# The pair stages of a fused transformer kernel: two heads' scores side by side, turned neighbour values, masks on triangular tiles, gates in one product

## Chip, cores and metric

One core of one Trainium2 chip runs the whole program in one launch. The metric is device microseconds from the first to the last instruction and what lies around them; lower is better. Everything is float32.

## What is computed

The reference runs two transformer stacks one after the other on 256 latent and 256 context tokens of width 1024. The change touches only the second stack's two layers (numbered 2 and 3), and of these only the token mixers:

```python
def mlstm_group(q, k, v, o, gates, ..., b_gate, norm_g, cos, sin, need_ctx):   # 8 heads of 64
    ...                                   # gates -> log_i, log_f, forward and backward
    hx_f, hc_f = direction(False, i_fw, f_fw, ic_fw, fc_fw)    # causal scan: context, then latent tokens
    hx_b, hc_b = direction(True, i_bw, f_bw, ic_bw, fc_bw)     # the same, reversed
    y = head_layernorm(hx_f + hx_b, norm_g) * sigmoid(o)

def neighborhood_attention(q, k, v, qc, kc, vc, rpb, rows, need_ctx):          # 8 other heads of 64
    s = concatenate([q @ k_local + bias (masked), q @ k_context])
    p = softmax(s);  y = p @ [v_local; v_context]

y = concatenate([y_m, y_n]);  x = x + g1 * (y @ w_out)
```

The kernel computes the scan without chunks: for a head and a direction, the weight of key s for query t is exp(a[s] - max + mask), where a is a row over keys and the max a column over queries. The scores are multiplied by these weights, summed for the divisor, divided, and the two directions added; the result is the matrix that multiplies the values. Layer 2 does this for all 512 tokens (4 tiles of 128 queries; latent queries see 512 keys, context queries the 256 context keys), layer 3 for the 256 latent queries only (2 tiles).

## The kernel before

The program is one long list of phases (`PLAN`), and each engine has its own function that walks this list; engines meet at semaphores, and each engine runs its instructions in the order written. Weights stream from HBM through a ring of 8 units of 512 KB by the SP queue. For layers 2 and 3 the phases are norm1, `gates`, `pairs`, `mix2` (the output product), norm2 and the MLP.

`gates` (line 1123): TensorE makes the 2 x 32 gate rows of the input and of the forget gates in two runs of 8 products over 512 tokens, each with 64 weight columns, both into partitions 0 to 63 of two PSUM banks (line 1130), then the values of both mixers (line 1145). ScalarE and VectorE turn the gates into the row a (`g_a`, partitions 0 to 63 of one arena slot: head h of direction d is one partition) and the columns `gcol`.

`pairs` (TensorE from line 1185, ScalarE from 1587, VectorE from 2152, GpSimd's queue from 594): four iterations, one for each pair of heads. An iteration has two halves. In the **first half** the scan's n = 0 to `per`-1 runs (`per` is 8 in layer 2, 4 in layer 3; head e = n // tiles, tile t = n % tiles): a score product on 64 rows (`score`, line 1206), VectorE's log weights (`log_weights`, line 2174: row a plus column plus a full mask, two instructions), ScalarE's exponential (line 1631), VectorE's `weighted` (lines 2187 to 2197: product with the scores and sum, divisor, sum of the two directions), four or two transposes (line 1215), ScalarE's copy (1625), the value product (1224) and the copy into `tok` (1653). Between them TensorE runs the 16 projections of the neighbour mixer of this pair (`neighbour_products`, line 1154). In the **second half** the neighbour attention runs over the same n: score, bias and maximum on VectorE (2208, 2209: `maxes`), exponential on ScalarE (1638: `exps`), transposes, copy, value product, and VectorE's division into `tokn` (2217: `outs`); between them TensorE runs the 24 projections of the next pair's scan (`mlstm_products`, line 1154; rotation at 1169), in the last iteration parts of the output product (857). VectorE's `rope(i + 1)` and the next pair's first log weights stand late in this half (n = 6 in layer 2, n = 3 in layer 3).

GpSimd only issues transfers (lines 594 to 619). For pair i it waits in this order: for the scan projections of pair i-1, then loads the weights `pair_m`; for the neighbour projections of pair i-1 (`na_acc`, which end with the first half of iteration i-1), then loads `pair_n` and after it, by `arow` (line 605), the four rows a of pair i, head 0 forward and backward, then head 1 forward and backward: each one partition of `g_a` copied to 128 partitions, 256 KB. Then it waits for the end of iteration i-1 and loads the bias. VectorE may use a head's rows when both have landed (`pm_arow[e]`).

Of the kernel before, what the change touches and what calls it, by code (L numbers as in the profile page):

```python
# [76 lines left out]
EARLY_TILES, NEXT_TILES, LAST_TILES = (6, 7, 1), (2, 3), (0, 5, 4)  # L77
# [135 lines left out]
def build(nc, stream, head_w, pair_m, pair_n, na_bias, sg_w, masks, consts, params, xT, ctxT, ctx2T, outT):  # L213
    units = TOTAL["unit"]
    with ExitStack() as ctx:
# [37 lines left out]
        qkraw = sb("qkraw", [P, 2, TOK])  # L253
# [17 lines left out]
        maskt = carve(2, 4, TOK)  # L271
        nabias = carve(2, 2, LAT)
        osig = carve(TOK)
        arow11 = carve(TOK)
        tokn = carve(4, P)
        tok = sb("tok", [P, 4, P])
        arow3 = sb("arow3", [P, 3, TOK])
        arows = ((arow3[:, 0, :], arow3[:, 1, :]), (arow3[:, 2, :], arow11))
# [132 lines left out]
        pm_logw = sem("pm_logw")  # L411
# [19 lines left out]
        na_o = sem("na_o")  # L431
        na_fm = sem("na_fm")
# [103 lines left out]

        def h_wait(eng, ph, c):
# [36 lines left out]
        def _(pool):  # L574
            pool.dma_start(sgw[:, :], sg_w[0]).then_inc(sgw_in, 16)
            for ph in PLAN:
# [13 lines left out]
                if ph.kind == "gates" and ph.layer == 2:  # L590

                    pool.wait_ge(gate_mm, 1)
                    pool.dma_start(maskt[:, :, :, :], masks).then_inc(masks_in, 16)
                if ph.kind == "pairs":
                    Q0 = ph.at.pair
                    N0, per = ph.at.pairtile, 2 * ph.tiles
                    pool.wait_ge(gate_mm, 2 * ph.at.gates)
# [26 lines left out]
        def _(pe):  # L624
# [498 lines left out]
            def gates(ph):  # L1123

                s = unit_in(ph.at.unit, 0)
                for e in range(2):
                    for k in range(DC):
                        if e == 0:
                            xn_in(ph, k)
                        m = pe.matmul(PS[0:64, e, :], ring[:, s, k * P + 64 * e:k * P + 64 * e + 64], xn[:, k, :],  # L1130
                                      start=k == 0, stop=k == DC - 1)
                        if e == 0 and k == 0:
                            m.then_inc(weights_used, 1)
                    if k:
                        m.then_inc(gate_mm, 1)
# [52 lines left out]
            def pairs(ph):  # L1188
# [11 lines left out]
                def score(i, n, qk, free, ready):  # L1200
                    e, t = n // tiles, n % tiles
                    keys = 0 if t < 2 else LAT
                    if n >= 2:
                        pe.wait_ge(free, i * per + (N0 + n - 1))
                    r = slice(64 * e, 64 * e + 64)
                    pe.matmul(PS[:, 6 + n % 2, keys:TOK], qk[r, 0, t * P:(t + 1) * P], qk[r, 1, keys:TOK],  # L1206
                              start=True, stop=True).then_inc(ready, 1)

                def turned(i, n, made, copied, turned_):
                    k0 = 0 if n % tiles < 2 else 2  # L1210
# [3 lines left out]
                    for k in range(k0, 4):  # L1214
# [3 lines left out]
                def value(i, n, mixer, copied, left, pv):  # L1218
                    e, k0 = n // tiles, 0 if n % tiles < 2 else 2
                    if n >= 1:  # L1220
                        pe.wait_ge(left, i * per + (N0 + n))
                    pe.wait_ge(copied, i * per + (N0 + n + 1))
                    for k in range(k0, 4):
                        m = pe.matmul(PS[:, 1, 0:HD], probsT[:, n % 2, k * P:(k + 1) * P],  # L1224
                                      vall[:, mixer, k, bass.ds(i * P + e * HD, HD)], start=k == k0, stop=k == 3)
                    m.then_inc(pv, 1)

                def turn_tok(src, bank, sem_):
                    for t in range(tiles):
                        m = pe.transpose(PS[:, bank, t * P:(t + 1) * P], src[:, t, :], ident)  # L1230
                    m.then_inc(sem_, 1)

                def iteration(i, last):

                    pe.wait_ge(pm_rope, i + (Q0 + 1))
                    step = 2 * DC // per
                    score(i, 0, qkraw, pm_p, pm_score)
                    for n in range(per):
                        if n + 1 < per:
                            score(i, n + 1, qkraw, pm_p, pm_score)  # L1240
                        neighbour_products(ph, i, n * step, n * step + step // 2)
                        if n == 0:
                            pe.wait_ge(pair_done, i + (Q0 + CREDIT))
                        turned(i, n, pm_p, pm_pT, pm_turned)
                        neighbour_products(ph, i, n * step + step // 2, (n + 1) * step)
                        value(i, n, 0, pm_pT, pm_o, pm_pv)

                    step = 3 * DC // per
# [3 lines left out]
                    def early(slot):  # L1252

                        each = -(-len(rows) // (2 * per - 4))
                        for k, m_ in rows[slot * each:(slot + 1) * each]:
# [5 lines left out]
                    score(i, 0, qkna, na_exp, na_score)  # L1261
                    for n in range(per):
                        if n + 1 < per:
                            score(i, n + 1, qkna, na_exp, na_score)
                        if last:
                            early(2 * n)
                        else:
                            mlstm_products(ph, i + 1, n * step, n * step + step // 2)
                        turned(i, n, na_exp, na_pT, na_turned)
                        if last:  # L1270
                            early(2 * n + 1)
                        else:
                            mlstm_products(ph, i + 1, n * step + step // 2, (n + 1) * step)
                        if n == 0:
                            pe.wait_ge(pm_o, i * per + (N0 + per))
                        value(i, n, 1, na_pT, na_o, na_pv)
                        if n == 1:
                            pe.wait_ge(pm_normed, i + (Q0 + 1))
                            turn_tok(tok, 4, pm_fm)
# [3 lines left out]
                    pe.wait_ge(na_o, i * per + (N0 + per))  # L1283
                    turn_tok(tokn, 0, na_fm)
# [5 lines left out]
                with pe.Fori(0, HP - 1) as i:  # L1290
                    iteration(i, False)
                iteration(HP - 1, True)
# [21 lines left out]
        def _(act):  # L1314
# [258 lines left out]
            def gates(ph):  # L1573

                G = ph.at.gates
                act.wait_ge(gate_mm, 2 * G + 2)
                o, _ = COLS[("b_gate", ph.layer)]
                link(act.activation(g_soft, PS[0:64, 1, :], ACT.Abs, bias=par[0:64, o + 1:o + 2]))
# [7 lines left out]
            def pairs(ph):  # L1586
# [33 lines left out]
                def transposed(i, n, turned_, pv, sem_):  # L1620
                    k = 0 if n % tiles < 2 else LAT
                    act.wait_ge(turned_, i * per + (N0 + n + 1))
                    if n >= 2:
                        act.wait_ge(pv, i * per + (N0 + n - 1))
                    act.activation(probsT[:, n % 2, k:TOK], PS[:, 0, k:TOK], ACT.Copy).then_inc(sem_, 1)

                def weigh(i, n):
                    k = 0 if n % tiles < 2 else LAT
                    w = (wt0, qkn)[n % 2]
# [883 lines left out]
```

## Time and profile before

| | us |
|---|---|
| median of three runs (lowest, highest) | 3619.14 (3617.6, 3629.02) |
| the profiled execution, whole | 3622.91 |
| its span, first to last instruction | 3621.2 |
| four iterations of layer 2's pairs, from the first score to the last iteration's second half | 2287.1 to 2538.7 |
| the same of layer 3 | 3123.95 to 3335.7 |

The profile is of one execution. Its page gives each engine's busy share, the chain of work that ended last and the costliest groups of instructions; other views list instructions in order of time (merged where they follow one another), who waited for whom, transfers with their time from issue to landing, and the busy time of each engine in chosen stretches. TensorE is PE, its weight loads PEld, VectorE DVE, ScalarE ACT, GpSimd POOL. A float32 product is recorded as two MATMULs.

### The profile page before, as it was taken

What the parts mean: (1) busy time and instruction counts of PE and PEld (TensorE: products, weight loads), DVE (VectorE), ACT (ScalarE), POOL (GpSimd) and SP (SyncE); (2) the same over time, 40 slices, a digit from 0 to 9 for tenths busy, and PEclk for the clock granted to TensorE, in tenths of its full rate; (3) what the DMA queues carried; (4) which work ended last, traced back from release to release, by engine and by line L of the source; (5) the groups of instructions that cost most, each with busy time, mean ns of one, the idle gap of its engine ahead of it and who ended that gap; (6) DMA issues with size and microseconds to landing.
All of it is one profiled execution on the core that took longest, in us unless ns stands there. A gap on an engine that the chain in (4) does not pass through costs nothing.

```text
span 3621.2 us, 43427 instructions
## 1 busy us (share of the span) xinstructions
PE 3478.5 (96%) x16116; PEld 2581.9 (71%) x16116; DVE 1420.2 (39%) x3403; ACT 653.6 (18%) x1290; POOL 41.1 (1%) x80
## 2 busy tenths in 40 slices
PE   7999999989999999999999999999999999978999
PEld 4888855555888878887657884445488885555788
DVE  3444523333444554454341002466255453354100
ACT  2000022531000020001351002343210002233100
POOL 0000000000000000000000000000000000000000
PEclk8999999989999999999999999999999999988999
DMA  5443231543222232224374448464132224574443
GB/s 222 163 159 138 88 111 62 204 148 122 82 93 82 88 123 88 88 88 142 130 296 157 151 151 176 49 72 29 54 121 90 85 88 128 82 75 35 169 153 108
DMA packets 114634, 424.28 MB, mean 117 GB/s; under 512 B 12864, under 2 KB 16064, under 8 KB 112320
## 3 DMA queue, kind: packets, MB, share of 16 engines
q1 hardware_dynamic: 104256, 376.49, 30.0%
q0 software_dynamic: 7872, 42.73, 10.2%
q10 hardware_dynamic: 2368, 3.10, 0.2%
q8 instruction: 101, 1.65, 0.2%
q14 instruction: 37, 0.30, 0.0%
HBM read 412.83 MB, written 1.05 MB: 114 GB/s over the span
## 4 chain that ended last, share of the span: by engine, by line
PE 87%; DMA 5%; DVE 3%; ACT 2%; issue 2%; SPq 0%; POOL 0%; DVEq 0%; ACTq 0%
PE PS L784 27%; PE PS L836 16%; PE PS L717 12%; PE PS L897 7%; PE PS L1154 5%; DMA mix<-arena 3%; PE PS L1145 3%; PE PS L857 2%; PE PS L639 2%; DMA ring<-stream 2%; PE PS L987 2%; PE PS L1224 1%; PE PS L1206 1%; PE PS L700 1%; PE PS L1069 1%
## 5 line engine op out<-in xcount | busy, mean ns | idle before, releaser
L717 PE MATMUL PS<-xn,ring 128*128 128x256 f32 (+1 forms) x1664 | 423.7, 416 | 4.1 <-DMA ring<-stream 2.9
L717 PEld LDWEIGHTS PS<-xn,ring 128*128 128x128 f32 x1664 | 315.8, 191 | 106.1 <-issue 64.2
L784 PE MATMUL PS<-xn,ring 128*128 128x256 f32 x1312 | 302.2, 384 | 6.4 <-DMA ring<-stream 4.3
L784 PEld LDWEIGHTS PS<-xn,ring 128*128 128x128 f32 x1312 | 249.2, 192 | 59.5 <-issue 19.1
L1154 PE MATMUL PS<-xn,arena 128*128 128x512 f32 (+1 forms) x640 | 284.0, 566 | 6.6 <-ACT mix L1600 5.2
L897 PE MATMUL PS<-arena,ring 128*128 (+2 forms) x1120 | 274.2, 408 | 1.6 <-DVE arena L1773 1.6
L897 PEld LDWEIGHTS PS<-arena,ring 128*128 128x128 f32 x1120 | 214.9, 192 | 60.0 <-issue 34.0
L836 PE MATMUL PS<-xn,ring 128*128 128x256 f32 x752 | 223.7, 379 | 0.0
L836 PE MATMUL PS<-arena,ring 128*128 128x256 f32 x784 | 202.1, 380 | 0.3
L836 PE MATMUL PS<-xn 128*128 128x256 f32 x752 | 193.0, 379 | 0.0
L1154 PEld LDWEIGHTS PS<-xn,arena 128*128 128x128 f32 x640 | 115.1, 201 | 98.4 <-issue 85.6
L1391 ACT ACTIVATE arena<-PS 128x256 f32<-128x256 f32 x82 | 31.0, 382 | 815.8 <-PE PS L784 815.8
L836 PEld LDWEIGHTS PS<-arena,ring 128*128 128x128 f32 x784 | 148.0, 190 | 24.3 <-issue 4.7
L639 PE MATMUL PS<-ring,cond 128*32 128x512 f32 x960 | 143.2, 611 | 17.6 <-ACT cond L1329 10.5
L784 PE MATMUL PS<-xn,wt 128*128 128x256 f32 x656 | 154.5, 379 | 4.0 <-ACT xn L1375 4.0
L836 PEld LDWEIGHTS PS<-xn,ring 128*128 128x128 f32 x752 | 142.9, 190 | 19.4
L836 PEld LDWEIGHTS PS<-xn 128*128 128x128 f32 x752 | 142.9, 190 | 19.4
L784 PE MATMUL PS<-xn,probs 128*128 128x256 f32 x656 | 155.4, 380 | 0.0
L784 PE MATMUL PS<-qkt,ring 128*128 128x256 f32 x656 | 155.0, 379 | 0.0
L784 PE MATMUL PS<-qkn,probsT 128*128 128x256 f32 x656 | 155.0, 379 | 0.0
L784 PE MATMUL PS<-qkraw,ring 128*128 128x256 f32 x656 | 154.3, 379 | 0.0
L1831 DVE TENSOR_TENSOR sa<-PS,arena 128x256 f32<-128x256 f32 x66 | 28.0, 425 | 297.4 <-PE PS L784 297.4
(264 smaller groups left out, 4503.8 us busy)
## 6 DMA issues: line engine op xcount, KB each, us to landing
ring<-stream SPq DMA_DIRECT2D x716, 512.0 KB, 3.4
arena<-pair_m POOLq DMA_DIRECT2D x8, 1536.0 KB, 7.2
arena<-pair_n POOLq DMA_DIRECT2D x8, 1024.0 KB, 5.3
arow<-arena POOLq DMA_DIRECT2D x24, 256.0 KB, 21.3
mix<-head_w POOLq DMA_DIRECT2D x16, 320.0 KB, 3.3
mix<-na_bias POOLq DMA_DIRECT2D x8, 512.0 KB, 16.3
mix<-masks POOLq DMA_DIRECT2D x1, 2048.0 KB, 8.9
mix<-arena POOLq DMA_DIRECT2D x8, 256.0 KB, 38.7
```

Of the source, the lines that this page charges most:

```text
L639: m = pe.matmul(PS[q:q + 32, banks[0], :], cond[:, k + kk, :], ring[:, s, half * 512:half * 512 + 512], start=k == 0, stop=k == DC - 2)
L700: m = pe.matmul(PS[:, bank, t * P:(t + 1) * P], ident[0:rows, 32 * t:32 * t + 1].broadcast_to([rows, P]), src[0:rows, :], start=True, stop ...
L717: m = pe.matmul(PS[:, bank, 0:tokens], ring[:, s, k * P:(k + 1) * P], xn[:, k, 0:tokens], start=k == 0, stop=k == DC - 1)
L784: m = pe.matmul(out, weights, moving, start=k == 0, stop=k == 3)
L836: m = pe.matmul(region(np_, name, 7), *weights[name], start=i == 0 and name in ("P1", "P3", "P5", "P4"), stop=True, skip_group_check=True)
L857: return pe.matmul(PS[:, out_bank(m_), 0:ph.tokens], ring[:, unit_in(ph.at.unit, k), m_ * P:(m_ + 1) * P], merged2[:, k, 0:ph.tokens], sta ...
L897: m = pe.matmul(PS[:, out_bank(m_), 0:ph.tokens], ring[:, s, m_ * P:(m_ + 1) * P], rhs, start=isinstance(i, int) and k == 0, stop=True, sk ...
L987: m = pe.matmul(PS[:, j, 0:cols], headw[:, (o + k) * P:(o + k + 1) * P], src[:, k, 0:cols], start=k == 0, stop=k == n - 1)
L1069: m = pe.matmul(PS[:, 7, 0:VD], probsT[:, t % 2, k * P:(k + 1) * P], hval[:, k, bass.ds(i * VD, VD)], start=k == k0, stop=k == 3)
L1145: m = pe.matmul(PS[:, 4 + t, :], xn[:, 2 * u + k, t * P:(t + 1) * P], ring[:, s, k * 512:(k + 1) * 512], start=u == 0 and k == 0, stop=u = ...
L1154: return pe.matmul(PS[:, bank, 0:tokens], pairw[:, weights, k * P:(k + 1) * P], xn[:, k, 0:tokens], start=k == 0, stop=k == DC - 1)
L1206: pe.matmul(PS[:, 6 + n % 2, keys:TOK], qk[r, 0, t * P:(t + 1) * P], qk[r, 1, keys:TOK], start=True, stop=True).then_inc(ready, 1)
```

## The change

- **Gates.** One run of 8 products with all 128 weight columns into one bank; the forget gates lie on partitions 64 to 127, and VectorE and ScalarE read them there.
- **Order.** n now means tile t = n // 2 and head e = n % 2. The scores of both heads of a tile are issued together, one on rows 0 to 63 and one on rows 64 to 127, into two banks; one call for two n.
- **Masks.** The 2 MB of full masks become two triangles of 128 x 128 (`tri`). VectorE's `own_weights` adds them once for each head to the row a (two instructions on all tiles, into `ltri4`); ScalarE's `weigh` makes the exponentials from rows or `ltri4` with the column as bias, in 2 to 5 pieces for each n, and leaves out tiles that a direction can't see; the second direction's arithmetic is cut to the tiles that both see (`BOTH`). Tile 0 takes its keys in the order 1, 2, 3, 0, for which `rope` makes a copy of one key tile (`keys5`). `log_weights` goes.
- **Neighbour values.** The values are the 64 weight columns and the turned probabilities move: the output comes out turned, both heads in one bank. The reciprocal sums are spread by a product with the identity (`neighbour_sums`), copied by ScalarE and multiplied in at the end; `outs`, `tokn` and one turning go.
- **Place of the next pair's first steps.** `own_weights(i + 1, 0)` and `own_weights(i + 1, 1)` stand in VectorE's second half at n = 1 and n = 2; `rope(i + 1)` stays at n = 6 or 3. The rows are loaded at the same place of GpSimd's list, with another wait ahead of them.
- **TensorE.** The projections are cut into 2 per + 1 portions in the second half, the loop over pairs is written out, and in the last iteration 12 + 18 rows of the output product stand in it in place of 18 + 12.

```diff
@@ TensorE, gates
-                for e in range(2):
-                    for k in range(DC):
...
-                        m = pe.matmul(PS[0:64, e, :], ring[:, s, k * P + 64 * e:k * P + 64 * e + 64], xn[:, k, :],
+                for k in range(DC):
+                    xn_in(ph, k)
+                    m = pe.matmul(PS[:, 0, :], ring[:, s, k * P:(k + 1) * P], xn[:, k, :],
+                                  start=k == 0, stop=k == DC - 1)
@@ GpSimd, arow(i, e)
                         if i:
-                            pool.wait_ge(pm_logw, i * per + N0 - per + (e + 1) * ph.tiles)
+                            pool.wait_ge(pm_w, i * per + N0 - 1 + e)
                         for d in range(2):
                             row = 32 * d + 2 * i + e
                             pool.dma_start(arows[e][d], g_a[row:row + 1, :]...broadcast_to([1, P, TOK]))\
                                 .then_inc(pm_arow[e], 16)
@@ TensorE, pairs
+                def scores(i, t):
+                    cols = SPAN[t]
+                    for e in range(2):
+                        r = slice(64 * e, 64 * e + 64)
+                        keys = keys5[r, P:P + TOK] if t == 0 else keys5[r, cols]
+                        pe.matmul(PS[:, pm_bank(2 * t + e), cols], qkraw[r, 0, t * P:(t + 1) * P], keys,
+                                  start=True, stop=True).then_inc(pm_score, 1)
...
                     for n in range(per):
+                        beside(2 * n)
+                        if n % 2 == 0 and n // 2 + 1 < tiles:
+                            neighbour_scores(i, n // 2 + 1)
+                        if n % 2 == 0 and n:
+                            neighbour_values(i, n // 2 - 1)
                         turned(i, n, na_exp, na_pT, na_turned)
+                        beside(2 * n + 1)
...
+                    beside(2 * per)
...
+                    neighbour_sums(i)
+                    neighbour_values(i, tiles - 1)
@@ VectorE, pairs
+                def own_weights(i, e):
                     dve.wait_ge(pm_arow[e], i * 32 + 32 * (Q0 + 1))
                     for d in range(2):
+                        ins = tt(tiled(ltris[e][d][:, 0:T]), tiled(arows[e][d][:, 0:T]),
+                                 tri[:, d, :]...broadcast_to([P, tiles, P]), ALU.add)
+                    ins.then_inc(pm_ltri, 1)
@@ VectorE, second half of iteration(i, last)
                     for n in range(per):
                         if n >= 1 and n + 1 < per:
                             maxes(i, n + 1)
-                        if not last and n == ROTATE_AT // (3 * DC // per):
-                            rope(i + 1)
-                            log_weights(i + 1, 0)
-                        outs(i, n)
-                        if not last and n == ROTATE_AT // (3 * DC // per):
-                            log_weights(i + 1, 1)
                         if n == 0:
                             dve.wait_ge(pm_std, i + (Q0 + 1))
...
+                        if not last and n in (1, 2):
+                            own_weights(i + 1, n - 1)
+                        if not last and n == spot_of(ROTATE_AT, per) // 2:
+                            rope(i + 1)
+                    dve.wait_ge(na_exp, i * per + (N0 + per))
+                    dve.reciprocal(small[:, 48:48 + per], small[:, 40:40 + per]).then_inc(na_rinv, 1)
```

## Rows read from the trace of the kernel before

**Rows 1.** The page: engine busy times, and the chain that ended last, by engine.
```profile
PE 3478.5 (96%) x16116; PEld 2581.9 (71%) x16116; DVE 1420.2 (39%) x3403; ACT 653.6 (18%) x1290; POOL 41.1 (1%) x80
...
PE 87%; DMA 5%; DVE 3%; ACT 2%; issue 2%; SPq 0%; POOL 0%; DVEq 0%; ACTq 0%
```

**Rows 2.** Stretches: length, busy PE, PEld, DVE, ACT, POOL, clock, DMA share, GB/s.
```profile
2287.10:2322.20 35.10, 34.72 (x121) 18.17 (x121) 28.82 (x88) 14.02 (x27) 0.41 (x1) 0.86 0.05 21
2322.20:2361.20 39.00, 38.33 (x149) 21.16 (x149) 17.89 (x43) 16.13 (x33) 2.24 (x5) 1.00 0.95 54
2361.20:2394.80 33.60, 30.85 (x121) 15.83 (x120) 27.07 (x85) 12.53 (x27) 1.42 (x3) 1.00 0.17 64
...
3123.95:3148.78 24.83, 24.76 (x88) 14.83 (x88) 17.26 (x44) 9.33 (x14) 0.47 (x1) 0.82 0.08 33
3148.78:3174.50 25.72, 25.25 (x113) 16.67 (x113) 12.49 (x30) 10.41 (x19) 2.20 (x5) 1.00 0.96 69
3174.50:3208.93 34.43, 25.17 (x88) 16.54 (x88) 15.95 (x43) 10.05 (x15) 1.52 (x3) 0.80 0.52 72
...
3298.57:3335.70 37.13, 26.55 (x89) 16.54 (x88) 16.02 (x43) 10.05 (x15) 0.53 (x1) 0.77 0.37 24
```

**Rows 3.** Instructions in order of time, layer 3's second pair after the wait.
```profile
3254.18 1.11 PE L1215 MATMUL PS<-cst,probs 128*128 128x128 f32 x4 [8.87 <-DVE probs L2197]
...
3256.80 1.81 PE L1224 MATMUL PS<-arena,probsT 128*128 x8
```

**Rows 4.** Who waited for whom in layer 3's pairs: total us, times, longest.
```profile
DVE wt L2174 <- DMA mix<-arena: 31.0, 3, 10.5
```

**Rows 5.** Instructions in order of time: GpSimd's issues in layer 2's first iteration.
```profile
2321.79 0.53 POOL L612 DMA_DIRECT2D arena<-pair_n  x1 [38.13 <-PE PS L1154]
2322.31 1.61 POOL L605 DMA_DIRECT2D arow<-arena  x3
2323.91 0.54 POOL L605 DMA_DIRECT2D mix<-arena  x1
```

**Rows 6.** Transfers issued from 2322.2, 2322.8 and 2323.85: KB, median us to landing.
```profile
arow<-arena POOLq DMA_DIRECT2D x1, 256.0 KB, 12.4
...
arow<-arena POOLq DMA_DIRECT2D x2, 256.0 KB, 17.0
...
mix<-arena POOLq DMA_DIRECT2D x1, 256.0 KB, 39.4
```

**Rows 7.** Instructions in order of time: the gates' products in layer 2.
```profile
2196.48 8.80 PE L1130 MATMUL PS<-xn,ring 128*64 128x512 f32 x20
```

**Rows 8.** Instructions in order of time: scores, projections and values on TensorE.
```profile
2307.78 1.12 PE L1206 MATMUL PS<-qkraw 64*128 64x512 f32 x2
2308.83 1.12 PE L1154 MATMUL PS<-xn,arena 128*128 128x512 f32 x2
...
2311.27 1.10 PE L1224 MATMUL PS<-arena,probsT 128*128 x8
...
2333.69 0.70 PE L1206 MATMUL PS<-sa 64*128 64x256 f32 x2
...
2334.32 1.12 PE L1154 MATMUL PS<-xn,arena 128*128 128x512 f32 x2
```

**Rows 9.** The page's costliest groups: products with 32 weight columns in four column groups.
```profile
L639 PE MATMUL PS<-ring,cond 128*32 128x512 f32 x960 | 143.2, 611 | 17.6 <-ACT cond L1329 10.5
```

**Rows 10.** Instructions in order of time: VectorE and ScalarE in layer 2's second half.
```profile
2334.63 0.41 DVE L2209 TENSOR_REDUCE small<-PS 128x1 f32<-128x256 f32 x1
...
2335.08 0.47 ACT L1638 ACTIVATE probs<-PS,small 128x256 f32<-128x256 f32 x1 [3.69 <-DVE small L2209]
...
2354.43 0.69 DVE L2164 TENSOR_TENSOR qkraw<-qkraw,cst 128x512 f32<-128x512 f32 x1
...
2355.77 1.41 DVE L2174 SCALAR_TENSOR_TENSOR wt<-arow,arena,mix 128x512 f32<-128x512 f32 x2
```

**Rows 11.** Stretch behind the wait of rows 3, columns as in rows 2.
```profile
3254.20:3267.20 13.00, 13.00 (x30) 7.66 (x31) 7.40 (x20) 2.75 (x5) 0.00 (x0) 0.54 0.03 12
```

More of the change, by code:

```diff
@@ L410, in build @@
         pm_score = sem("pm_score")
[L411 removed]
+        pm_ltri = sem("pm_ltri")
         pm_w = sem("pm_w")
@@ L535, in out_bank, with pm_bank, na_bank, spot_of @@
             return (m + 4) % 8
+        def pm_bank(n):
+            return (6, 4)[n // 2 % 2] + n % 2
+        def na_bank(n):
+            return (4, 6)[n // 2 % 2] + n % 2
+        def spot_of(x, per):
+            return next(s for s in range(2 * per + 1) if x < 3 * DC * (s + 1) // (2 * per + 1))
         def h_wait(eng, ph, c):
@@ L1198, in pairs, with neighbour_scores @@
                 m.then_inc(gate_turned, 1)
[L1200 to L1207, printed above, removed]
+                def scores(i, t):
[5 more added lines that the diff above has]
+                                  start=True, stop=True).then_inc(pm_score, 1)
+                def neighbour_scores(i, t):
+                    if t >= 2:
+                        pe.wait_ge(na_exp, i * per + (N0 + 2 * t - 2))
+                    for e in range(2):
+                        r = slice(64 * e, 64 * e + 64)
+                        pe.matmul(PS[:, na_bank(2 * t + e), SPAN[t]], qkna[r, 0, t * P:(t + 1) * P],
+                                  qkna[r, 1, SPAN[t]], start=True, stop=True).then_inc(na_score, 1)
                 def turned(i, n, made, copied, turned_):
-                    k0 = 0 if n % tiles < 2 else 2
                     pe.wait_ge(made, i * per + (N0 + n + 1))
@@ L1220, in value @@
                     if n >= 1:
-                        pe.wait_ge(left, i * per + (N0 + n))
-                    pe.wait_ge(copied, i * per + (N0 + n + 1))
-                    for k in range(k0, 4):
[L1224 to L1228, printed above, removed]
+                        pe.wait_ge(pm_o, i * per + (N0 + n))
@@ new lines, in neighbour_sums, with turn_tok @@
+                def neighbour_sums(i):
+                    pe.wait_ge(na_rinv, i + (Q0 + 1))
+                    for n in range(per):
+                        t, e = n // 2, n % 2
+                        m = pe.matmul(PS[64 * e:64 * e + 64, 5, t * P:(t + 1) * P],
+                                      small[:, 48 + n:49 + n].broadcast_to([P, HD]), ident, start=True, stop=True)
+                    m.then_inc(na_spread, 1)
+                def turn_tok(i):
+                    pe.wait_ge(pm_normed, i + (Q0 + 1))
@@ L1289, in pairs @@
                 pe.wait_ge(gate_cols, 2 * ph.at.gates)
-                with pe.Fori(0, HP - 1) as i:
-                    iteration(i, False)
-                iteration(HP - 1, True)
+                for i in range(HP):
+                    iteration(i, i == HP - 1)
             def mlp(ph):
@@ L1643, in iteration @@
                     step = 2 * DC // per
+                    act.wait_ge(na_pv, i * tiles + N0 // 2)
                     for n in range(per):
@@ L1664, in iteration @@
                                            scale=1.0 / HD).then_inc(pm_std, 1)
-                        if not last and n == ROTATE_AT // step:
+                        if n == per - 1:
+                            act.wait_ge(na_spread, i + (Q0 + 1))
+                            act.activation(out_chunk(i, HP), PS[:, 5, 0:T], ACT.Copy).then_inc(na_inverse, 1)
+                        for j in range(3):
+                            if not last and n == min(spot_of(DC * (j + 1) - 1, per) // 2, per - 1):
+                                mlstm_copy(i + 1, j)
+                        if not last and n == per - 2:
                             weigh(i + 1, 0)
@@ L1668, in iteration, with out_chunk @@
                             weigh(i + 1, 1)
-                        for j in range(3):
-                            if not last and n == (DC * (j + 1) - 1) // step:
-                                mlstm_copy(i + 1, j)
+                def out_chunk(i, first):
+                    return merged2[:, first + i, 0:T] if isinstance(i, int) else                         merged2[:, bass.ds(i + first, 1), 0:T].rearrange("p o n -> p (o n)")
+                act.wait_ge(gate_cols, 2 * G)
                 weigh(0, 0)
@@ L2228, in iteration @@
                     for n in range(per):
-                        if n >= 1 and n + 1 < per:
-                            log_weights(i, n + 1)
                         weighted(i, n)
```

253 lines of the change are left out of this document (134 added, 119 removed).

## The prediction

> **What bounds the kernel now.** I read the page first: TensorE is busy for 96% of the span and holds 87% of the chain that ended last [rows 1]. So a microsecond taken from TensorE counts, wherever it has no gap. Then I cut the pairs into their halves [rows 2]. Layer 2: the first half takes 33.6 us (35.1 in the first iteration, at a granted clock of 0.86), the second 39.0 with TensorE busy 38.3. VectorE is busy for 27.1 of 33.6 and for 17.9 of 39.0. Layer 3 is another case: its first pair's first half takes 24.8 us, its second pair's 34.4 and its last 37.1 with 25.2 and 26.6 us of TensorE work. Who waited for whom says why: VectorE's log weights waited three times, 31.0 us in all, for a transfer into the row tiles [rows 4], and TensorE then stood 8.87 us for VectorE [rows 3]. The rows a are thus the second resource to follow. In layer 2 they cost nothing only because they are asked for late.
>
> **When the rows land.** GpSimd issues the next pair's weights at 2321.79, then four rows, 0.54 us apart, from 2322.31 to 2323.91 [rows 5]; call 2322.2, where the second half begins, T. The first row lands 12.4 us after its issue; the median of the first two is 17.0, so the second takes 21.6; the fourth takes 39.4 [rows 6]. Head 0 is therefore complete at 2322.85 + 21.6 = 2344.4, or T + 22, and head 1 at 2323.91 + 39.4 = 2363.3, or T + 41. They come one after the other, some 9.5 us for 256 KB, or 27 GB/s. The DMA engines show a share of 0.95 in this half at 54 GB/s in all [rows 2]. Layer 3's lists are the same, and I use the same times there.
>
> The change leaves the order of GpSimd's list, the source (one partition) and the bytes of these rows as they are. The new wait ahead of them (pm_w) ends within the first half, before na_acc, which GpSimd has waited for by then. So T + 22 and T + 41 stay. The Trainium skill ("SBUF — State Buffer", DMA port swizzle) says that a transfer whose partitions lie on one port runs at about 27 GB/s; by that rule a new place of the destination can't bring the rows sooner, and the trace agrees with its 27 GB/s.
>
> **The second half: the wait that is added.** VectorE now runs own_weights for head 0 at n = 1 and for head 1 at n = 2, and each waits for that head's rows. Behind them in its queue stand maxes(3) and maxes(4), and behind these ScalarE's exponential and TensorE's transposes, which stand in TensorE's order ahead of the remaining projections. Before, the first use was at n = 6: the log weights began at 2355.77, T + 34 [rows 10].
>
> Layer 2. Head 0 lands at T + 22; own_weights is two additions of 512 columns, 2 x 0.69 [rows 10]; tile n = 3 is turned at about T + 26, where TensorE came by at T + 15. Until the next stop it has three projections, the last scores and one value product, to T + 30. Head 1 lands at T + 41.1; two additions 1.4, the maximum 0.41, the exponential 0.47 [rows 10] and the steps between: turned(4) at T + 43.8. From there TensorE has 12 of the 24 projections left (portions 9 to 16 of 17): 12 x 0.86 = 10.3 (two records at 0.43, since four and sixteen of them took 8.80 [rows 7]). The rotation is two products of 256 columns at 0.63 [rows 8], 1.3; eight transposes, two turned value groups, the turning of tok and the spread sums at 0.13 a record (eight in 1.10 [rows 8]) are 3.5 to 5.7, as two column groups overlap or not. Sum 15.1 to 17.3; I take 16.2, so T + 60 at full clock. TensorE comes out of 13 us of idling, though: behind a wait of 8.87 us [rows 3] the granted clock was 0.54 for 13.0 us [rows 11], near the 1.2 GHz level, and eight value records took 1.81 in place of 1.10 [rows 3, 8]. That costs 0 to 6.5 us; I take 3.5. Second half: **63.5 us in place of 39.0**, in three iterations (the last has no next pair): +73.5.
>
> Layer 3. After T + 41.1 VectorE has own_weights (two additions of 256 columns, some 0.41 each by the reduction of that size), rope (three of 512 and a small copy, 2.4) and the reciprocal; the spread sums can start at T + 44.5, and they and the last value group take 1.5 to 3.2: **46.5 in place of 25.7**, three times.
>
> **The first half.** Per pair of heads eight scores, in layer 2 four of 512 keys at 1.05 (2307.78 to 2308.83) and four of 256 at 0.63 (2333.69 to 2334.32) [rows 8]: 6.7 us, in layer 3 four, 4.2 us. The trace has no two products on different rows next to each other. Their pair price lies between two scores (no gain) and one. The nearest row is that of products with 32 columns in four column groups: 960 records are busy for 143.2 us, 0.149 each against the 0.43 of a whole-array record [rows 9, 7], so neighbours on different groups do overlap. I take one score per pair: -3.4 in layer 2, -2.1 in layer 3. The Trainium skill says the same of rows ("TensorE: Matmul & The Clock Gate", Part 3 on packing small matmuls); it measured 3.07 times for four row tiles, and no run here shows it.
>
> VectorE loses log_weights, 1.41 for each n with 512 keys [rows 10], and the divisions; 30 exponentials take the place of 8 on ScalarE, at most 30 x 0.47 = 14.1 more on 12.5 busy of 33.6 [rows 2, 10], so below the half's length in layer 2; both hide behind TensorE. If ScalarE's pieces come between a transpose and its copy, they cost up to 0.6 us for each n; I take nothing and keep this for a rival. First half of layer 2: 31.7, then 30.2 three times (from 35.1 and 33.6, the last taken like the others). Layer 3: 24.8 - 2.1 = 22.7 in all four, since the wait for rows has moved out of the first half; that first 24.8 already has a slow stretch in it.
>
> **Gates.** Of the 20 records in 8.80 us [rows 7] the 16 of the second run go: 7.0 us in each layer, wholly on TensorE, and everything behind moves forward with it: -14. The mask's 2 MB and the written-out loop: nothing, no one waited for either.
>
> **Last second halves** (no rows are asked for): scores -3.4 and -2.1, the other turning, values and sums cancel to about -1 in all: -6.5.
>
> **Sum.** Layer 2, first score to the last iteration's second half: 31.7 + 3 x 30.2 + 3 x 63.5 = 312.8, against 2538.7 - 2287.1 = 251.6: +61. Layer 3: 4 x 22.7 + 3 x 46.5 = 230.3, against 3335.7 - 3123.95 = 211.8: +18.5. Gates -14, last halves -6.5. Together **+59 us**: the profiled execution's 3622.9 would become 3682, the median of the runs, which is 3.8 lower, **3678**.
>
> Ends: without the slow clock -10, first halves 1.5 shorter by VectorE's relief -12, tails 1 shorter -6: 3650, and 3638 with the last halves freer. Scores that don't overlap +27 and 3 us more of slow clock three times +9: 3714.
>
> **Rivals.**
> 1. *Faster: the rows come in time.* Then the second halves keep only their savings: layer 2 31.7 + 3 x 30.2 + 3 x 35.6 = 229.1, -22; layer 3 4 x 22.7 + 3 x 23.6 = 161.6, -50, for the old wait of rows 4 goes too; with gates and last halves -93: 3526. What decides is the fourth landing: each microsecond earlier gives six (three iterations, two layers), so +59 is used up at T + 31, one 9.5 us transfer sooner. For it: nothing in the rows; against it: 12.4, 21.6 and 39.4 us with engines at 0.95. 0.09.
> 2. *The change doesn't do what it says: scores one after the other.* The wait stays, and the first halves and the last second halves keep their score time: 59 + 27, 3705. For it: no such pair in the trace; against it: rows 9. 0.11.
> 3. *ScalarE's pieces bound the first half*: 0.6 us for each of 48 n, +29: 3707. For it: four or five instructions in place of one between a copy and the next; against it: 12.5 busy of 33.6. 0.05.
>
> **How the numbers follow.** My forecast has 0.72: 3678. The range 3638 to 3714 holds it and rivals 2 and 3 almost whole, and leaves out rival 1 and some edges. Within 0.3% (11 us, about what can be told from no change here) falls only a half-hidden wait, 0.03; faster has rival 1 and a little more, 0.1; slower the rest, 0.87.
>
> **What would show it.** Right: VectorE waiting for a DMA at own_weights twice in each of six second halves, about 12 and 18 us; two gaps of TensorE in layer 2's second halves, 8 to 15 us each; second halves near 63 and 46 us; first halves of layer 3 even, near 23; the gates' products 7 us shorter; scores of the two heads starting together. Wrong: rows that land before T + 31, maxima that are done ahead of the wait, or second halves that stay near 39 us.

## The result, and the profile after

| | us |
|---|---|
| the changed kernel, median of four runs (lowest, highest) | 3661.54 (3656.94, 3663.03) |
| the kernel before, run beside it, median of four | 3621.06 |
| ratio, with its 95% interval | 1.0107 (1.0087 to 1.0126) |
| the profiled execution of the changed kernel, its span | 3656.94, 3655.2 |

The change costs 40 us by the medians, 39 (32 to 46) by the ratio. One of E1's four executions took 12891.86 us at a granted clock of 0.553 and stays out of its median below. The two profiled executions differ by 34.0 us (before: 3622.91). Read the page of the changed kernel first: engines, and the chain that ended last.

```profile
PE 3405.2 (93%) x16156; PEld 2534.0 (69%) x16156; DVE 1352.2 (37%) x3259; ACT 677.3 (19%) x1440; POOL 41.1 (1%) x80
...
PE 83%; DMA 8%; DVE 3%; ACT 3%; issue 2%; POOL 0%; SPq 0%; DVEq 0%; ACTq 0%
```

Against [rows 1] TensorE works 73.3 us less and VectorE 68.0 us less; yet the span grows by 34.0 us, so TensorE idles for 107 us more. The chain has moved from TensorE (87% to 83%) to DMA (5% to 8%). Where, the halves say (first and second half of layer 2's first two pairs, then of layer 3's first and the first half of its second; columns as in [rows 2]).

```profile
2276.45:2307.45 31.00, 29.93 (x121) 14.59 (x121) 20.92 (x76) 16.98 (x48) 0.39 (x1) 0.90 0.06 24
2307.45:2368.25 60.80, 36.26 (x160) 18.73 (x160) 14.90 (x29) 14.23 (x35) 2.26 (x5) 0.80 0.61 35
2368.25:2397.80 29.55, 27.04 (x122) 13.99 (x121) 19.09 (x73) 19.15 (x48) 1.45 (x3) 1.00 0.19 72
2397.80:2459.60 61.80, 38.69 (x162) 19.34 (x162) 14.90 (x29) 14.26 (x35) 2.26 (x5) 0.78 0.60 34
...
3149.55:3170.85 21.30, 20.27 (x90) 12.30 (x90) 12.48 (x40) 10.40 (x27) 0.51 (x1) 0.92 0.10 41
3170.85:3217.25 46.40, 25.47 (x121) 16.80 (x120) 10.78 (x25) 11.91 (x24) 2.15 (x5) 0.79 0.80 46
3217.25:3237.65 20.40, 18.94 (x92) 11.81 (x90) 11.51 (x37) 10.73 (x26) 1.63 (x4) 0.99 0.28 104
```

The first halves are shorter than in [rows 2] (29.5 for 33.6, 20.4 for 34.4 with its wait). The second halves went from 39.0 to 60.8 and from 25.7 to 46.4, with TensorE busy for 36.3 and 25.5 of them. What it waited for stands in the list of waits over both layers' pairs (total us, times, longest):

```profile
DVE mix L2263 <- DMA mix<-arena: 179.8, 12, 17.0
...
PE PS L1242 <- ACT probsT L1671: 63.1, 6, 13.2
PE PS L1265 <- ACT probsT L1671: 40.2, 5, 12.2
PE PS L1275 <- DVE small L2335: 37.6, 3, 13.1
```

L2263 is `own_weights`. It waited for its rows twelve times, twice in each of the six second halves that load rows. In [rows 4] the wait for rows was 31.0 us, three times. The other three rows are its shadow on TensorE, 141 us: transposes (L1242), values (L1265) and spread sums (L1275) wait for a ScalarE or VectorE result that stands behind `own_weights`. In order of time, VectorE and then TensorE of the first second half (in brackets the idle time ahead and what ended it):

```profile
2330.50 1.29 DVE L2263 TENSOR_TENSOR mix<-mix 128x512 f32<-128x512 f32 x2 [14.27 <-DMA mix<-arena]
2347.99 1.29 DVE L2263 TENSOR_TENSOR mix<-mix 128x512 f32<-128x512 f32 x2 [15.12 <-DMA mix<-arena]
```

```profile
2307.45 1.13 PE L1234 MATMUL PS<-sa 64*128 64x512 f32 x4 [0.30 <-ACT sa L1653]
...
2317.68 1.09 PE L1265 MATMUL PS<-probsT,arena 128*64 128x128 f32 x16
...
2334.31 1.09 PE L1242 MATMUL PS<-cst,probs 128*128 128x128 f32 x4 [13.23 <-ACT probsT L1671]
...
2350.75 1.98 PE L1265 MATMUL PS<-probsT,arena 128*64 128x128 f32 x16 [11.20 <-ACT probsT L1671]
```

T is again the start of the second half, 0.4 us behind the issue of `pair_n`; here 2307.45. Head 0's rows are there at T + 23.0 (T + 21.7 to T + 22.4 in the other five second halves), head 1's at T + 40.5 (to T + 40.7), and TensorE has its two gaps of 13.2 and 11.2 us.

### The profile page after: what moved, and what is told of

Same layout as the page of the kernel before. It is cut to its first block, busy times and chain, and to the rows that moved or that the text cites. A ratio compares the mean times of both kernels' runs of the same rounds, so it can differ in the third digit from the quotient of the medians.

```text
span 3655.2 us, 43237 instructions
## 1 busy us (share of the span) xinstructions
PE 3405.2 (93%) x16156; PEld 2534.0 (69%) x16156; DVE 1352.2 (37%) x3259; ACT 677.3 (19%) x1440; POOL 41.1 (1%) x80
## 3 DMA queue, kind: packets, MB, share of 16 engines
q1 hardware_dynamic: 104256, 376.49, 29.5%
## 4 chain that ended last, share of the span: by engine, by line
PE 83%; DMA 8%; DVE 3%; ACT 3%; issue 2%; POOL 0%; SPq 0%; DVEq 0%; ACTq 0%
PE PS L806 27%; PE PS L858 16%; PE PS L739 11%; PE PS L919 7%; DMA mix<-arena 6%; PE PS L1173 3%; PE PS L1164 3%; PE PS L879 2%; PE PS L661 2%; DMA ring<-stream 2%; PE PS L1009 2%; PE PS L722 1%; PE PS L1091 1%; PE PS L1074 1%; PE PS L708 1%
## 5 line engine op out<-in xcount | busy, mean ns | idle before, releaser
L1173 PE MATMUL PS<-xn,arena 128*128 128x512 f32 (+1 forms) x640 | 274.4, 556 | 5.3 <-ACT mix L1647 3.9
L806 PE MATMUL PS<-qkrow,ring 128*128 128x256 f32 x656 | 154.3, 379 | 0.0
L806 PEld LDWEIGHTS PS<-xn,wt 128*128 128x128 f32 x656 | 124.4, 190 | 23.7 <-DVE wt L1912 6.9
## 6 DMA issues: line engine op xcount, KB each, us to landing
h<-xT ACTq DMA_DIRECT2D x1, 1024.0 KB, 21.2
```

The source lines that it names most:

```text
L806: m = pe.matmul(out, weights, moving, start=k == 0, stop=k == 3)
L1173: return pe.matmul(PS[:, bank, 0:tokens], pairw[:, weights, k * P:(k + 1) * P], xn[:, k, 0:tokens], start=k == 0, stop=k == DC - 1)
```

## Experiments

Times are medians. The kernel before, run beside them, took 3624.49 us (E1 to E4) and 3625.36 us (E5 to E10); the ratio, with its interval, is to that kernel, taken over the executions, so that it can differ from the quotient of the two medians by up to 0.0005. Each experiment edits the changed kernel, except E2 and E5, which edit the kernel before, and E6, which edits E1.

**E1 and E2: rows from HBM.** The 64 rows a are written once per layer into a tensor in HBM, and `arow` spreads them from there, in the changed kernel (E1) and in the kernel before (E2).

```diff
+    pool.dma_start(g_rows, g_a).then_inc(rows_out, 16)      # once per layer, then waited for
-    pool.dma_start(arows[e][d], g_a[row:row + 1, :]...broadcast_to([1, P, TOK]))
+    pool.dma_start(arows[e][d], g_rows[row:row + 1, :].broadcast_to([P, TOK]))
```

> The changed kernel, but the gate rows are written to HBM once per layer and every row is spread from there, so that a row should land in a few microseconds and not one after the other at 9.5 us. Theory (the rows' landing sets six second halves): VectorE's two waits at own_weights go, second halves fall from about 61 to about 36 us in layer 2 and from 46 to about 24 in layer 3, three each: 3661 - 75 - 68 = about 3518 (3500 to 3545). Rival (the loss comes from the new steps themselves, longer chains on ScalarE and VectorE, and the wait only shows where TensorE stands anyway): second halves stay above 50 and 38, time above 3600.

> The kernel before with the same rows from HBM. Theory: layer 2 doesn't change, as its rows were in time; layer 3 loses three waits of about 10 us of VectorE and the slow clock behind them, its first halves 2 to 4 fall from 34 to 38 us to about 24: 3620 - 36 = about 3584 (3575 to 3595). Rival (in the kernel before these waits lay beside other work): 3610 to 3620. The difference to the changed kernel with rows from HBM is what the rest of the change is worth: about 65 us by the theory.

E1 took **3497.38 us**, 0.9649 (0.9629 to 0.9668), 2.6 us below its range (why, under the rivals further down). E2 took **3584.25 us**, 0.9893 (0.9877 to 0.9910), as expected. Transfers of the rows in the first second half of the changed kernel and of E1 (KB each, median us to landing):

```profile
mix<-arena POOLq DMA_DIRECT2D x4, 256.0 KB, 26.9
```

```profile
mix<-g_rows POOLq DMA_DIRECT2D x4, 256.0 KB, 5.8
```

E1's second half, columns as in [rows 2], and its `own_weights` in order of time:

```profile
2308.28:2341.35 33.07, 32.96 (x161) 16.78 (x161) 14.81 (x29) 14.45 (x35) 2.26 (x5) 1.00 0.19 64
```

```profile
2316.98 1.28 DVE L2266 TENSOR_TENSOR mix<-mix 128x512 f32<-128x512 f32 x2
2319.25 1.28 DVE L2266 TENSOR_TENSOR mix<-mix 128x512 f32<-128x512 f32 x2
```

Without the wait there is no idle time ahead of `own_weights`, TensorE is busy for 32.96 of 33.07 us, and its granted clock is 1.00 in place of 0.80. So the late rows, with all that follows from them, cost 3661.5 - 3497.4 = 164 us in the changed kernel, and only 3624.5 - 3584.3 = 40 us in the kernel before, all of it in layer 3: from the first score to the last iteration's second half layer 2 takes 252.8 us in E2 (251.6 before) and layer 3 172.0 (211.8 before). Compared without late rows, the rest of the change is worth 3497.4 - 3584.3 = -87 us. E2, layer 2 and layer 3, columns as in [rows 2]:

```profile
2289.62:2542.44 252.82, 243.04 (x924) 129.91 (x924) 163.81 (x472) 100.19 (x201) 10.61 (x20) 0.98 0.13 46
3125.32:3297.29 171.97, 165.11 (x688) 104.92 (x688) 102.62 (x260) 70.45 (x116) 10.62 (x20) 0.95 0.19 69
```

**E3 and E8: one more row.** A fifth row is spread between head 0's two and head 1's two, for the second, third and fourth pair; in E3 it is read from partition 0, in E8 from the pair's own partition.

```diff
                         arow(i, 0)
+                        if i:
+                            pool.dma_start(spare, g_a[0:1, :]...)          # E8: g_a[2 * i:2 * i + 1, :]
                         arow(i, 1)
```

> The changed kernel with one more row transfer (256 KB, to a spare tile that nobody reads) between head 0's and head 1's rows of pairs 1 to 3. Theory: head 1 lands 9.5 us later, and each microsecond costs six: 3661 + 57 = about 3718 (3705 to 3725). Rival (the wait is partly cover for other work): plus 0 to 30.

> e3_one_more_row with the additional row read from the partition of the pair's own head 0 and not from partition 0. Theory (it now stands in line with the pair's own rows in all three pairs): head 1 lands 9.5 us later in six second halves, 3661 + 57 = about 3718 (3705 to 3725). Rival (the miss in e3_one_more_row was that a later landing costs less than a microsecond for each): 3675 to 3690.

E3 took **3679.98 us**, 1.0154 (1.0137 to 1.0170): +18 us in place of +57, a miss; it falls into the rival's 0 to 30, but for another reason, as E8 shows. E8 took **3716.85 us**, 1.0256 (1.0238 to 1.0274): +55, as expected. The second `own_weights` of layer 2's first two second halves, E3 and then E8:

```profile
2358.36 1.29 DVE L2269 TENSOR_TENSOR mix<-mix 128x512 f32<-128x512 f32 x2 [25.18 <-DMA mix<-arena]
...
2448.78 1.29 DVE L2269 TENSOR_TENSOR mix<-mix 128x512 f32<-128x512 f32 x2 [16.57 <-DMA mix<-arena]
```

```profile
2357.38 1.29 DVE L2269 TENSOR_TENSOR mix<-mix 128x512 f32<-128x512 f32 x2 [25.17 <-DMA mix<-arena]
...
2457.68 1.29 DVE L2269 TENSOR_TENSOR mix<-mix 128x512 f32<-128x512 f32 x2 [25.95 <-DMA mix<-arena]
```

In E8 the fifth row delays head 1 by 9.7 us (T + 50.2 to T + 50.4) in all six second halves: 6 x 9.7 = 58 against 55. In E3 it does so in each layer only for the second pair (partitions 2, 34, 3, 35), whose rows are the first that a second half loads; the third pair's (4, 36, 5, 37) and the fourth's (6, 38, 7, 39) come at T + 40.7 and T + 41.8 in layer 2 and at T + 41.7 and T + 40.7 in layer 3, within 1.3 us of the time without it. Two of six: 2 x 9.7 = 19 against 18. So six us of time for each us of head 1's landing holds here, and a row read from partition 0 costs next to nothing (0.1 to 1.3 us of landing) between rows of partitions 4 to 7 and 36 to 39, but not between those of 2, 3, 34 and 35. The Trainium skill ("SBUF — State Buffer", The DMA port swizzle) puts partitions 0 to 3 and 32 to 35 on one port and 4 to 7 and 36 to 39 on another; the trace agrees, with 9.7 us against at most 1.3.

**E4: the wait late.** `own_weights` for head 0 moves from n = 1 to n = per - 2, for head 1 behind VectorE's last multiplication of the second half.

```diff
-                        if not last and n in (1, 2):
-                            own_weights(i + 1, n - 1)
+                        if not last and n == per - 2:
+                            own_weights(i + 1, 0)
...
+                    if not last:
+                        own_weights(i + 1, 1)
```

> The changed kernel with the rows as they are, but VectorE takes up head 0's rows at the last but one step of the second half and head 1's after the half's last product. Theory (it is the place in VectorE's list that turns the landing into a stall of the whole second half): layer 2's second halves fall to about 36, and what is left of the wait (T + 41) is met in the next first half, 6 to 9 us; per iteration about -18 in layer 2 and -6 in layer 3: 3661 - 72 = about 3590 (3565 to 3615). Rival (a late landing costs the same wherever it is waited for): 3650 to 3665.

E4 took **3583.88 us**, 0.9884 (0.9867 to 0.9900), as expected. The rows come at the same time, and in layer 2 the wait ahead of `own_weights` has shrunk:

```profile
2330.24 1.29 DVE L2263 TENSOR_TENSOR mix<-mix 128x512 f32<-128x512 f32 x2 [4.33 <-DMA mix<-arena]
2348.39 1.30 DVE L2263 TENSOR_TENSOR mix<-mix 128x512 f32<-128x512 f32 x2 [6.16 <-DMA mix<-arena]
```

T is 2307.84 here: T + 22.4 and T + 40.6, near the times of the changed kernel. From the start of one second half to the next it takes 71.8 and 71.9 us in layer 2 (90.4 and 91.3 in the changed kernel), and 61.7 and 61.6 in layer 3 (66.8 and 67.4), where waits of 11.0 to 13.7 us remain. So nearly half of the 164 us, 78, is the place of the wait in VectorE's order and not the rows themselves.

**E5: the gates alone**, in the kernel before.

```diff
-                for e in range(2):
-                    for k in range(DC):
-                        m = pe.matmul(PS[0:64, e, :], ring[:, s, k * P + 64 * e:k * P + 64 * e + 64], xn[:, k, :], ...
+                for k in range(DC):
+                    m = pe.matmul(PS[:, 0, :], ring[:, s, k * P:(k + 1) * P], xn[:, k, :], ...
```

> The kernel before with the gates' products in one run of 8 and nothing else. Theory: the second run's 7 us of TensorE go in each of two layers and everything behind moves forward: minus 14 (12 to 15). Rival (the gates' chain on ScalarE and VectorE or the stream of weights sets the values' start): minus 0 to 6.

E5 took **3609.60 us**, 0.9957 (0.9942 to 0.9971): -15.8 for the 14 expected, 0.8 beyond its range of 12 to 15; the interval alone reaches from -10 to -21.

**E6: both heads' scores on the same rows**, in E1, so that no late row covers their price. Head 1's scores are then computed from head 0's rows.

```diff
-                        r = slice(64 * e, 64 * e + 64)
+                        r = slice(0, 64)
```

> e1_rows_hbm with head 1's scores, of both mixers, taken from rows 0 to 63 like head 0's, so that the two products lie on the same rows (head 1's result is then not the reference's). Theory (neighbours on different rows overlap, and a score is worth its time on TensorE): each pair costs one score more, 1.05 or 0.63 us, over both halves 16 x 3.4 in layer 2's and 8 x 1.05 a pair in layer 3: 4 x 6.7 + 4 x 4.2 = 43 for 8 pairs of heads, or 3541 (3530 to 3545). Rival (part of it falls into TensorE's waits for VectorE in the first halves): plus 20 to 30.

**3528.94 us**, 0.9735 (0.9718 to 0.9753): 31.6 us more than E1, and 1 us below its range. Two products' four records in E6, and the same in E1:

```profile
2318.89 1.98 PE L1237 MATMUL PS<-sa 64*128 64x512 f32 x4
```

```profile
2310.39 1.13 PE L1237 MATMUL PS<-sa 64*128 64x512 f32 x4
```

One product's two records took 1.12 us in [rows 8]: on different rows two products cost one. The prices differ by 0.85 for 512 keys and 0.43 for 256, 34 us over all pairs. The time shows 31.6, but not all of it is theirs. A second half grows by 2.3 us in layer 2 and 1.6 in layer 3 (2.6 and 1.7 by the records), a later first half only by 1.2 and 0.5, as TensorE idles less there (1.4 us for 2.5, 0.5 for 1.4). The first half of each layer's first pair grows by 5.5: in E6 its first scores ran at the lower of the clock's two levels, in E1 only in part. The granted clock of these halves was 0.82 and 0.76 in E6, 0.94 and 0.92 in E1. The first four score records of layer 2, E6 and then E1:

```profile
2279.41 3.78 PE L1228 MATMUL PS<-qkrow 64*128 64x512 f32 x4 [0.75 <-ACT arena L1668]
```

```profile
2277.29 2.01 PE L1228 MATMUL PS<-qkrow 64*128 64x512 f32 x4 [0.75 <-ACT arena L1668]
```

By an estimate from these halves some 7 to 9 us of the 31.6 are the clock's. The 22 to 25 that are left fit the rival's 20 to 30 and not the 43 of the theory: part of the price falls into waits of the first halves.

**E7, E9, E10: which partitions, and in which order.** After E3 the question was whether the rows themselves can be carried side by side. E7 puts the gate rows on every fourth partition, so that head 0's and head 1's lie 4 apart. E9 has these places too and issues the transfers in turn, head 0 forward, head 1 forward, head 0 backward, head 1 backward. E10 has this order alone.

```diff
-                            row = 32 * d + 2 * i + e
+                            row = 32 * d + 4 * (2 * i + e)          # E7 and E9
...
-                        arow(i, 0)
-                        arow(i, 1)
+                        for d in range(2):                          # E9 and E10
+                            arow(i, 0, d)
+                            arow(i, 1, d)
```

> The changed kernel with the gate rows of one direction on every fourth partition (0, 4, ... 28) in place of 0 to 7, so that head 0's and head 1's rows lie four partitions apart; transfers, order and waits as they are. In e3_one_more_row the additional transfer, always from partition 0, delayed head 1 only in the first pair of a layer, whose rows lie on partitions 2, 3, 34 and 35. Theory (rows from neighbouring partitions wait for each other, those from others don't): head 1 lands with head 0 at about T + 22, so the second wait goes and the first stays; layer 2's second halves 48 in place of 61, layer 3's 32 in place of 46: 3661 - 39 - 43 = about 3580 (3565 to 3600). Rival (one queue works its transfers off one after the other, whatever the source): 3655 to 3665. The Trainium skill (SBUF, State Buffer: the DMA port swizzle) puts four neighbouring partitions, and those 32 further, on one port of about 27 GB/s, which is the theory's side.

> The gate rows lie on every fourth partition, as in e7, and the four row transfers of a pair are issued in turn: head 0 forward, head 1 forward, head 0 backward, head 1 backward. So neighbours in the queue always read partitions 4 apart. Theory that a row of another group of partitions is carried beside its neighbour in the queue (as the extra row of e3 was in four of six second halves): head 1's rows, 8 to 12 us sooner than e7's T + 37.3, land by T + 26 to T + 30, head 0's at T + 22 to T + 26, and at six us of time for each us of head 1's landing the kernel takes 3646 - 6 x 8 to 12 = 3575 to 3600 us. Rival, that the queue carries one row after the other whatever partition it reads: head 0 complete at T + 30, head 1 at T + 37 to 41 us, 3640 to 3665 us.

> The same order of issue with the rows on neighbouring partitions, as the change has them. Theory: transfers that read neighbouring partitions run one after the other, so head 0 is complete with the third, at about T + 31, head 1 with the fourth at T + 41 as before; the end of the second half hangs on the fourth, 3662 us within 12. Rival, that the order of issue alone brings the rows sooner: as e9, under 3640 us.

| | time, us | ratio (95%) | head 0 at T + | head 1 at T + |
|---|---|---|---|---|
| changed kernel | 3661.54 | 1.0107 (1.0087 to 1.0126) | 23.0 | 40.5 |
| E7, places | 3645.82 | 1.0052 (1.0034 to 1.0070) | 21.2 | 37.9 |
| E10, order | 3647.93 | 1.0058 (1.0040 to 1.0076) | 32.1 | 40.5 |
| E9, both | 3590.05 | 0.9900 (0.9882 to 0.9917) | 23.9 | 28.4 |

The last two columns are the starts of `own_weights` less T in layer 2's first second half; in the other five head 1's lie within 0.4 us of these and head 0's within 1.3. The rows of E7 (T = 2313.7), E10 (T = 2309.0) and E9 (T = 2315.0):

```profile
2334.87 1.29 DVE L2263 TENSOR_TENSOR mix<-mix 128x512 f32<-128x512 f32 x2 [12.39 <-DMA mix<-arena]
2351.62 1.29 DVE L2263 TENSOR_TENSOR mix<-mix 128x512 f32<-128x512 f32 x2 [14.38 <-DMA mix<-arena]
```

```profile
2341.03 1.30 DVE L2264 TENSOR_TENSOR mix<-mix 128x512 f32<-128x512 f32 x2 [23.28 <-DMA mix<-arena]
2349.49 1.29 DVE L2264 TENSOR_TENSOR mix<-mix 128x512 f32<-128x512 f32 x2 [6.10 <-DMA mix<-arena]
```

```profile
2338.85 1.29 DVE L2264 TENSOR_TENSOR mix<-mix 128x512 f32<-128x512 f32 x2 [15.06 <-DMA mix<-arena]
2343.39 1.29 DVE L2264 TENSOR_TENSOR mix<-mix 128x512 f32<-128x512 f32 x2 [2.17 <-DMA mix<-arena]
```

E7 missed its 3580: places alone bring 2.6 us. E10's order alone brings head 1 nothing. It is 14 us faster all the same, 2 us beyond its range, and its trace shows a cause: TensorE waits once for 22.2 us and then for 1.5, in place of 13.2 and 11.2, and what stands behind the second gap runs at full clock, 15.86 us for the changed kernel's 17.5. The six second halves are 0.9 to 2.9 us shorter, 9.0 in all (the two profiled executions, the quickest of the changed kernel and the slowest of E10, differ by 6.2). The stretch behind E10's second gap, columns as in [rows 2]:

```profile
2352.26:2368.12 15.86, 15.86 (x89) 8.81 (x89) 3.03 (x6) 5.13 (x16) 0.00 (x0) 1.00 0.00 1
```

Together places and order bring 12.1 us, and E9 lies within its range. A row of another group of partitions is carried beside its neighbour when the neighbours alternate. When two of one group stand ahead, it mostly waits behind both; that the queue is worked off in order would explain this, but it is argued here, not shown.

## Why the prediction came out as it did

It forecast 3678, slower, with 3638 to 3714 as its range; 3661.54 lies in it, and the mechanism is the one it named.

**The landings.** T + 22 and T + 41 were forecast, 21.7 to 23.0 and 40.5 to 40.7 measured. The change leaves the rows' source and order alone, and so they stay late; what was late enough for n = 6 is too late for n = 1 and n = 2.

**The second halves.** In layer 3 46.5 was forecast and 46.4 to 46.5 came, three times; so close a hit is in part luck. The spread sums start at T + 43.7 in place of T + 44.5, and they and the last values take 2.8 us in place of 2.0, at a granted clock of 0.50 that layer 3's sum did not have (in E10, behind a gap of 2.8 us, the same took 1.5):

```profile
3214.43:3217.25 2.82, 2.82 (x26) 2.49 (x26) 0.32 (x1) 1.52 (x2) 0.00 (x0) 0.50 0.00 0
```

In layer 2 63.5 was forecast, and 60.8, 61.8 and 62.1 came. The term that was mis-sized is the stretch behind the second gap, from 2350.75 to 2368.25: 17.5 us, where the working took 16.2 and 3.5 for a slow clock. The clock is what was too dear, as the same stretch in two pieces shows (columns as above):

```profile
2350.75:2357.00 6.25, 6.25 (x28) 3.92 (x29) 0.00 (x0) 1.50 (x6) 0.00 (x0) 0.72 0.01 3
2357.00:2368.25 11.25, 11.25 (x62) 6.08 (x60) 3.03 (x6) 3.65 (x11) 0.00 (x0) 1.00 0.00 0
```

After an idle of 11.2 us the granted clock was low only for the first 6.3 us, a mean of 0.72 between its two levels (1.2 and 2.4 GHz), where [rows 11] had 0.54 for 13.0; E10 gives the same work at full clock as 15.86 us (above), so that the price of the clock is 17.5 - 15.9 = 1.6, less than half of the 3.5 taken.

**The first halves.** Layer 2: 31.7 and 30.2 forecast, 31.0 and 29.3 to 29.55 measured. Layer 3: 22.7 forecast, 20.4 to 21.3 measured, in all 7 us of the miss. The 24.83 from which the step started [rows 2] had a clock of 0.82, and the new first halves have 0.92 to 0.99; the step carried the slow stretch along, and said so.

**Sum by layers.** The sum was made against the profiled execution: +59 forecast, +34.0 measured (+40 between the medians, since that execution is the quickest of its four). Layer 2 gave +52.5 (304.1 for 251.6) where +61 was forecast, layer 3 +11.0 (222.8 for 211.8) where +18.5 was: 16 of the 25 us. Outside of these stretches -20.5 was forecast for gates and last halves and -29.5 came: -10.65 ahead of layer 2's first score, -16.20 between the two stretches, -2.65 behind. Of the first, 3.2 us stand ahead of the gates' first product (2186.99 for 2190.20), where the kernels do the same, and are scatter; E5 prices the gates at -15.8 for the 14 forecast; the -10.5 that are left were forecast as -6.5 for the last second halves, which the next but one paragraph explains with the others.

**The slope.** Six us of time for each us of the fourth landing, with the break-even at T + 31. Against the changed kernel E8 gives 55.3 for 9.7 us, E7 -15.7 for -2.6 and E9 -71.5 for -12.1: 5.7 to 6.0 each. E10 doesn't fit such a slope: -13.6 with head 1 where it was, since the length of the second gap counts too. From +40 us the break-even comes at 40.5 - 40 / 5.9 = T + 33.7, and E9, at T + 28.4, is faster than the kernel before.

**The rivals.** Rows in time: not in this kernel, but E1 builds the case, and it takes 3497 where 3526 was worked out. Second halves are 33.1 there against 35.6 forecast, and 21.9 against 23.6: the prediction let the neighbour values, sums and turning nearly cancel, but the values' 16 records for both heads take 1.09 us (2317.68 above), where one head's 8 took 1.10 in [rows 8], so that both heads cost one. The first halves give the rest (29.5 and 20.0 against 30.2 and 22.7). Scores one after the other: refuted by the 1.13 us of four records. The text's 27 is for the first halves and the last second halves alone; by E6's records these would be 21, and 34 with the other second halves, of which 22 to 25 show in the time. ScalarE's pieces: the three waits of TensorE listed above go back to rows, and E1's first halves are shorter than forecast with all the pieces in them.

## What to carry to other kernels

When a step is moved forward on an engine, look up when its input lands before asking what the step costs: here every instruction behind it waits too, and two short steps of 1.3 us each, put in front of a late transfer, cost more than all that the rest of the change saves. Price that wait by what stands behind it and how often it comes (six us for each us), and see whether the input can come sooner: from HBM in place of one partition the same change makes the kernel 3.5% faster than before, the best of all versions measured. A saving is worth measuring with the wait out of the way, since a late transfer hides it: the rest of the change shows as -87 us only between E2 and E1.

## What the runs showed of the hardware

Rows spread from one SBUF partition to 128 came 8 to 10 us apart (in the changed kernel's first second half 13.3, 22.3, 31.5 and 38.8 us from their issues, which are 0.53 us apart), and four from HBM had a median landing of 5.8 us against 26.9. Four rows from two groups of partitions, issued in turn, were complete at T + 28.4 in place of T + 40.5 or, with the groups one behind the other, T + 37.9. The Trainium skill ("SBUF — State Buffer", Can I just issue two DMAs to hit both halves?) says that two transfers on tiles at partition 0 and at partition 64 serialize, with only 6% gained over a single one. No run here has that case; of the nearest, rows from two groups of partitions, E7 is like it (37.9 for 40.5, 6% sooner) and E9 is not (28.4, 30% sooner): between them the order of issue differs.

Two score products on different rows took 1.13 us in place of 1.98, and sixteen records of values for two heads as much as eight for one. Behind a gap of 11.2 us the granted clock was 0.72 for 6.3 us and then 1.00; behind one of 1.5 us, in E10, it was 1.00 from the start.
